# Seven products for eight in the key and value projections of a hybrid attention layer

## The chip, the cores and the metric

The kernel runs on the 8 cores of one Trainium2 chip. The metric is the device time in microseconds of the slowest core. Before the change the median of 3 runs is 763.67 us (760.62 to 766.76).

## What is computed

One layer of a streaming encoder in float32: D = 1024 features, 2048 tokens, feed-forward width 2816. Cut to what matters:

```python
h = rms_norm(x, attn_norm_g)
proj = einsum('bsd,de->bse', h, w_in)            # seven groups of 512 columns
qd, kd, vd, qr, fr, ir, gr = split(proj)
qd = rms_norm(qd per head of 64, q_norm_g) * 64**-0.5
kd = rms_norm(kd per head of 64, k_norm_g)
od = diff_attention(qd, kd, vd, lam)             # 4 heads, 2 softmax maps each, block-causal in chunks of 64
od = rms_norm(od, subln_g) * (1 - lam_init)
orr = hgrn2(silu(qr), 1 - f, ir, log f = log_sigmoid(fr))    # S_t = diag(f_t) S_{t-1} + k_t v_t^T
orr = rms_norm(orr, hgrn_norm_g) * silu(gr)
x = x + concat(od, orr) @ w_out
h = rms_norm(x, ffn_norm_g)
x = x + (silu(h @ w_gate) * (h @ w_up)) @ w_down
```

## The kernel before, in words

**Division.** Each core owns 256 of the 2048 tokens and sees all 8 blocks of 256: block 0 is its own, blocks 1 to 7 are the others, and masks make the order causal. So each core projects keys and values of all 2048 tokens itself, and queries, receptance (RQ) and gate of its own block alone. There is no traffic between cores.

**Numbers.** A float32 operand is split in two: ScalarE writes a rounded copy (high), VectorE the difference (low). A product of two operands is then three matmuls for each slab of 128 contraction rows: high x high, high x low and low x high, all into one PSUM bank of 128 x 512.

**Stage 1**, `project_own_and_keys`, computes the projections. Its work is a list of 38 units. A unit is one weight group for one tile of 128 tokens: 8 slabs x 3 = 24 matmuls of 128 x 512 (`unit`). The order is keys and values of blocks 0 and 1, the queries, and then keys and values of blocks 2 to 7, with RQ behind block 2 and the gate behind block 3. Raw x and weights come in pieces of 512 KB into a ring (`pieces_at`, the loads of SP). ScalarE (`split_high`) and VectorE (`split_low`) split them in the order of the units; both queues run strictly in the order in which the loop over units writes them. `sum_squares` needs the squares of x (ScalarE), folded by POOL, for the row norms. A key or query tile is normalised head by head: Square and Sqrt on ScalarE, a sum, a reciprocal and a scaling on VectorE (`finish`), four transposes on TensorE (`turn_norm`), and a split of the result (`norm_high`, `norm_low`). Then SP stores it to DRAM in four pieces (`store_norms`). Value tiles are scaled by ScalarE and stored.

**Stage 2**, `mix_tokens`, runs through the 8 blocks in 16 slots each. A slot holds a quarter of a forget or input projection (`quarter`), one bank of 512 scores (`score`) for one query tile of one head (2 maps x 4 banks for each), and the transposes and products with values of the tile before. The keys are loaded back from DRAM. VectorE masks a bank of scores and takes its maximum (`mask_scores`), ScalarE takes the exponentials, VectorE combines the two maps (`combine`), TensorE turns the combined weights (`turn_weights`) and weighs the values. The gated recurrence stands between them; POOL makes its level masks once and does part of its products later.

SP enters stage 2 like this: it waits for the products on block 6, loads the masks, waits for most keys' stores and the row norms, loads the queries, stores values and the last two key tiles, waits for every split and then loads keys.

**Stage 3**, `feed_forward`, does the output projection and the feed-forward part. Four of its weight pieces are loaded ahead of a wait for the end of the masking and weighing, the others behind it.

Stage 1 takes TensorE to about 245 us, stage 2 to about 520, and stage 3 the rest.

## Time and profile before

| | before |
|---|---|
| median of 3 runs | 763.67 us (760.62 to 766.76) |
| profiled execution | 761.8 us, span 760.1 |
| instructions, matmuls and transposes of TensorE | 11125, 4388 |
| TensorE matmul (PE) | 739.3 us, 97% |
| TensorE weight load (PEld) | 637.2 us, 84% |
| VectorE (DVE) | 397.2 us, 52% |
| ScalarE (ACT) | 350.8 us, 46% |
| GpSimd (POOL) | 102.9 us, 14% |
| HBM | 152 GB/s over the span |

The profile is of one execution, taken on the slowest core (core 7; the spans of the eight cores are 751.2 to 760.1 us). The span is the time between the first and the last recorded instruction; 1.7 us of the execution lie outside. A percentage is busy time over the span. Matmuls overlap, so the time that one costs is read from the distance of their starts. A wait of an engine is put down to the instruction that released it.

### The profile page before, as it was taken

What the parts mean: (1) busy time and instruction counts of PE and PEld (TensorE: products, weight loads), DVE (VectorE), ACT (ScalarE), POOL (GpSimd) and SP (SyncE); (2) the same over time, 40 slices, a digit from 0 to 9 for tenths busy, and PEclk for the clock granted to TensorE, in tenths of its full rate; (3) what the DMA queues carried; (4) which work ended last, traced back from release to release, by engine and by line L of the source; (5) the groups of instructions that cost most, each with busy time, mean ns of one, the idle gap of its engine ahead of it and who ended that gap; (6) DMA issues with size and microseconds to landing.
All of it is one profiled execution on the core that took longest, in us unless ns stands there. A gap on an engine that the chain in (4) does not pass through costs nothing.

```text
span 760.1 us, 11125 instructions; the slowest of 8 cores (751.2 to 760.1 us)
## 1 busy us (share of the span) xinstructions
PE 739.3 (97%) x4388; PEld 637.2 (84%) x4388; DVE 397.2 (52%) x613; ACT 350.8 (46%) x479; POOL 102.9 (14%) x94
## 2 busy tenths in 40 slices
PE   3999999999999999999999999999999999999998
PEld 2887898888888888989898989899788888888886
DVE  4563746374264346282836454453964564566441
ACT  5545645553424346263535353555753552345330
POOL 3200220232210970010211111000100000000000
PEclk9999999999999999999999999999999999889899
DMA  9376567555086837354553546282965756673801
GB/s 257 106 172 164 140 150 209 111 167 139 2 227 180 224 115 222 78 145 119 133 123 114 154 106 182 61 235 77 307 174 152 202 145 175 182 214 113 282 1 55
DMA packets 67731, 116.21 MB, mean 153 GB/s; under 512 B 5056, under 2 KB 32960, under 8 KB 67680
## 3 DMA queue, kind: packets, MB, share of 16 engines
q1 hardware_dynamic: 67632, 115.37, 55.2%
q8 instruction: 35, 0.57, 0.3%
q0 software_dynamic: 48, 0.13, 0.1%
q14 instruction: 16, 0.13, 0.1%
HBM read 99.76 MB, written 15.73 MB: 152 GB/s over the span
## 4 chain that ended last, share of the span: by engine, by line
PE 52%; DVE 1%; ACT 1%; issue 1%; ACTq 0%; DVEq 0%
PE ff_prod L1889 6%; PE ff_prod L1887 6%; PE ff_prod L1888 6%; PE ff_prod L1851 4%; PE ff_prod L1853 3%; PE ff_prod L1852 3%; PE mix_prod L1220 3%; PE mix_out L1288 3%; PE mix_prod L1221 3%; PE mix_prod L1222 2%; PE mix_prod L1227 2%; PE mix_prod L1229 2%; PE mix_prod L1228 2%; PE mix_state L1298 1%; PE mix_turned L1272 1%; PE mix_scores L1244 1%
## 5 line engine op out<-in xcount | busy, mean ns | idle before, releaser
L1652 DVE TENSOR_TENSOR ff_w_lo<-ff_raw,ff_w_hi 128x1024 fp32r<-128x1024 f32 x74 | 87.8, 1230 | 25.6 <-ACT ff_w_hi L1553 25.0
L1553 ACT ACTIVATE ff_w_hi<-ff_raw 128x1024 fp32r<-128x1024 f32 x74 | 73.4, 1053 | 24.0 <-PE ff_prod L1853 23.3
L1887 PE MATMUL ff_prod<-ff_w_hi,ff_h_hi 128*128 128x512 f32 (+1 forms) x192 | 75.0, 391 | 0.0
L1889 PE MATMUL ff_prod<-ff_w_hi,ff_h_lo 128*128 128x512 f32 (+1 forms) x192 | 74.6, 389 | 0.0
L1888 PE MATMUL ff_prod<-ff_w_lo,ff_h_hi 128*128 128x512 f32 (+1 forms) x192 | 74.4, 388 | 0.0
L1099 DVE CUSTOM_DVE_ANT_0 mix_expo<-mix_scores,mix_past_mask 128x512 f32<-128x512 f32 x48 | 33.1, 690 | 71.8 <-PE mix_scores L1245 71.8
L993 ACT ACTIVATE mix_wt<-mix_turned 128x512 f32<-128x512 f32 x32 | 19.2, 599 | 60.5 <-PE mix_turned L1272 60.4
L1889 PEld LDWEIGHTS ff_prod<-ff_w_hi,ff_h_lo 128*128 128x128 f32 x192 | 38.4, 200 | 6.7
L1888 PEld LDWEIGHTS ff_prod<-ff_w_lo,ff_h_hi 128*128 128x128 f32 x192 | 38.5, 201 | 6.6
L1887 PEld LDWEIGHTS ff_prod<-ff_w_hi,ff_h_hi 128*128 128x128 f32 x192 | 38.4, 200 | 6.5
L1099 DVE CUSTOM_DVE_ANT_0 mix_expo<-mix_scores,mix_own_mask 128x512 f32<-128x512 f32 x16 | 11.1, 691 | 51.3 <-PE mix_scores L1245 51.3
L1220 PE MATMUL mix_prod<-in_x_hi_past,in_w_b_hi 128*128 128x256 f32 x128 | 37.9, 296 | 0.0
L1220 PE MATMUL mix_prod<-in_x_hi_own,in_w_b_hi 128*128 128x256 f32 x128 | 37.6, 294 | 0.0
L1221 PE MATMUL mix_prod<-in_x_lo_own,in_w_b_hi 128*128 128x256 f32 x128 | 36.1, 282 | 0.0
L1221 PE MATMUL mix_prod<-in_x_lo_past,in_w_b_hi 128*128 128x256 f32 x128 | 36.1, 282 | 0.0
L1222 PE MATMUL mix_prod<-in_x_hi_past,in_w_b_lo 128*128 128x256 f32 x128 | 36.1, 282 | 0.0
L1222 PE MATMUL mix_prod<-in_x_hi_own,in_w_b_lo 128*128 128x256 f32 x128 | 36.1, 282 | 0.0
L1851 PE MATMUL ff_prod<-ff_w_hi,ff_f_hi 128*128 128x512 f32 x88 | 35.2, 400 | 0.0
L1853 PE MATMUL ff_prod<-ff_w_hi,ff_f_lo 128*128 128x512 f32 x88 | 35.1, 399 | 0.0
L1852 PE MATMUL ff_prod<-ff_w_lo,ff_f_hi 128*128 128x512 f32 x88 | 35.1, 399 | 0.0
L1576 ACT ACTIVATE ff_f_hi<-ff_turned 128x512 fp32r<-128x512 f32 (+1 forms) x12 | 6.2, 561 | 61.2 <-PE ff_turned L1842 61.2
L982 ACT ACTIVATE mix_expo<-mix_expo,all_neg_max 128x2048 f32<-128x2048 f32 x16 | 32.1, 2004 | 4.2 <-DVE all_neg_max L1108 4.1
(289 smaller groups left out, 1961.4 us busy)
## 6 DMA issues: line engine op xcount, KB each, us to landing
mix_keys<-keys SPq DMA_DIRECT2D x64, 256.0 KB, 4.7
proj_raw<-in_w_in SPq DMA_DIRECT2D x26, 512.0 KB, 8.0
ff_raw<-in_w_gate SPq DMA_DIRECT2D x22, 512.0 KB, 6.7
ff_raw<-in_w_up SPq DMA_DIRECT2D x22, 512.0 KB, 5.2
ff_raw<-in_w_down SPq DMA_DIRECT2D x22, 512.0 KB, 7.0
mix_v<-values SPq DMA_DIRECT2D x30, 256.0 KB, 4.3
proj_raw<-in_x_t SPq DMA_DIRECT2D x13, 512.0 KB, 7.0
keys<-proj_stage_hi SPq DMA_DIRECT2D x16, 256.0 KB, 3.6
```

The lines of the kernel that those rows point to most:

```text
L1099: nc.vector.tensor_tensor_reduce(out=expo[:, m, n * BANK:(n + 1) * BANK], in0=scores[k % 2][:], in1=mask, scale=1.0, scalar=2 * MASKED, op ...
L1220: pe.matmul(dst, wh[:, c, feat], xh[:, c, :], start=c == 0, stop=False)
L1221: pe.matmul(dst, wh[:, c, feat], xl[:, c, :], start=False, stop=False)
L1222: last = pe.matmul(dst, wl[:, c, feat], xh[:, c, :], start=False, stop=c == KS - 1)
L1553: nc.scalar.activation(w_hi[i % SPLITS][:], raw[i % RING][:], ACT.Copy).then_inc(hi_made, 1)
L1652: nc.vector.tensor_tensor(w_lo[i % SPLITS][:], raw[i % RING][:], w_hi[i % SPLITS][:].bitcast(F32), ALU.subtract).then_inc(lo_made, 1)
L1851: pe.matmul(out[:], hi[:, k, tok], wh[:, cols], start=first, stop=False)
L1852: pe.matmul(out[:], hi[:, k, tok], wl[:, cols], start=False, stop=False)
L1853: last = pe.matmul(out[:], lo[:, k, tok], wh[:, cols], start=False, stop=final)
L1887: pe.matmul(out, h_hi[:, k + m, tok], wh[:, m, :], start=k + m == 0, stop=False)
L1888: pe.matmul(out, h_hi[:, k + m, tok], wl[:, m, :], start=False, stop=False)
L1889: last = pe.matmul(out, h_lo[:, k + m, tok], wh[:, m, :], start=False, stop=k + m == KS - 1)
```

## The change

**Products.** Blocks 0, 1 and 2 are projected as before, in units of 24 matmuls. In blocks 3 to 7 the four units of a block (keys and values, two tiles) are replaced by seven products after Winograd's form of Strassen's scheme. The tokens are cut in two tiles of 128 (rows of A), the contraction in an upper and a lower half of 512 (columns of A, rows of B), and the two columns of B are the key and the value weights. A product is 4 slabs x 3 = 12 matmuls of 128 x 512, and seven of them are p1, p6, p7, p5, p2, p4, p3, in this order. p2 adds to p1's bank, p4 to p7's and p3 to p5's; VectorE adds the others together out of PSUM, five additions for a block, and ScalarE keeps a copy of p1.

**Operands.** The combinations of weights are made once, in steps 10 to 17, from the key and value weights loaded a second time by pairs of slabs (`w_pair`, a new input that holds the same numbers in another layout). They are made by VectorE, one of each slab by POOL, and split by ScalarE and VectorE (`pair_high`, `pair_low`, `subtract_pair`, `third_high`, `third_low`). The combinations of x are four POOL additions of 128 x 512 for a block (`combine_x`); squares are taken in quarters. The A operand of each product is split on its own (`a_high`, `a_low`), five or six products ahead from block 4 on, two or three ahead for the first products of block 3.

**Order.** The own block takes K, Q, V, RQ and gate in a row (10 jobs), then come blocks 1 and 2 (8 jobs, values first), then 35 products (jobs 18 to 52). Loads are placed by a small planner (`loads_at`): a piece goes to the ring slot whose holder is done first.

**The end of stage 1.** In block 7 the four quarters of the forget weights are split one for a product (steps 47 to 50), then the own x again (its two halves, steps 50 and 51), since its buffers held A operands. The four quarters of the input weights follow at the end of the products and inside the first block of stage 2, between the maskings of scores. The last key tile is turned, split and stored inside the first block of stage 2.

**Entry of stage 2.** SP waits for p2 of block 7, then loads queries, masks, four key banks, stores the last values, loads two more banks, stores the last key tile, loads the last banks. The last bank of both maps comes at the end of the first block's scores (`FIRST_SCORES`). POOL's level masks wait for the last split. Both gates of block 0 come ahead of its first exponential. In stage 3 four more loads stand ahead of the wait. Tiles in SBUF are allocated in another order.

The diff, cut to its core:

```diff
-    units = [(g, b, i) for g in (K, V) for b in range(2) for i in range(TT)] + [(Q, 0, i) for i in range(2)]
...
+    PRODUCTS = ("p1", "p6", "p7", "p5", "p2", "p4", "p3")
+    jobs = [(g, 0, i) for g in (K, Q, V, RQ, GATE) for i in range(2)]
+    jobs += [(g, b, i) for b in range(1, PLAIN + 1) for g in (V, K) for i in range(TT)]
+    jobs += [(p, b, 0) for b in SEVEN for p in PRODUCTS]
...
+    works_at[10] = [("pair", 0)]
+    works_at[11] = [("x", 2, 0), ("x", 2, 1)]
+    works_at[12] = [("pair", 1)]
+    works_at[13] = [("pair", 2)]
+    works_at[14] = [("sq", 3, 0), ("sq", 3, 1), ("pre", 3)]
+    works_at[15] = [("pair", 3), ("sq", 3, 2), ("a", 3, 0)]
+    works_at[16] = [("sq", 3, 3), ("t3", 0), ("t3", 1), ("a", 3, 1)]
+    works_at[17] = [("t3", 2), ("t3", 3), ("a", 3, 2)]
...
+    for n in range(job(4, 0), N):
+        step = max(n - 6, (21, 22, 22, 23, 23, 24, 25)[n - job(4, 0)] if n < job(5, 0) else 0)
+        works_at[step].append(("a", jobs[n][1], (n - FIRST) % NP))
...
+    for n, work in enumerate([("w", G_F, 0), ("w", G_F, 1), ("w", G_F, 2), ("w", G_F, 3), ("again", 0)]):
+        works_at[job(last, 1 + n)].append(work)
+    works_at[job(last, 5)].append(("again", 1))
+    works_at[N] += [("w", G_I, 0)]
+    works_at[N + 1] += [("w", G_I, k) for k in (1, 2, 3)]
...
+            def combine_x(b, step):
...
+                if step == 0:
...
+                    out = nc.gpsimd.tensor_tensor(s1_work, a21, a22, ALU.add)
+                elif step == 1:
...
+                    out = nc.gpsimd.tensor_tensor(s2_work, s1_work, a11, ALU.subtract)
+                elif step == 2:
...
+                    out = nc.gpsimd.tensor_tensor(a21, a11, a21, ALU.subtract)
+                else:
...
+                    out = nc.gpsimd.tensor_tensor(a12, a12, s2_work, ALU.subtract)
...
+            def a_high(work):
+                _, b, pos = work
+                k = a_index(b, pos)
+                if b > SEVEN.start:
+                    act.wait_ge(unit_done, job(b - 1, pos) + 1)
+                else:
+                    act.wait_ge(unit_done, FIRST if pos >= 3 else FIRST - 4)
...
+                nc.scalar.activation(a_place(pos)[0], a_source(b, pos), ACT.Copy).then_inc(a_hi, 1)
...
+            def a_low(work):
...
+                nc.vector.tensor_tensor(lo, a_source(b, pos), hi.bitcast(F32), ALU.subtract).then_inc(a_lo, 1)
...
+            def pair_low(work):
...
+                for n, (out, scalar, other_part) in enumerate(((b12, g0, b11), (b22, g1, b12), (b21, g1, b22))):
...
+                    nc.vector.scalar_tensor_tensor(out=out, in0=out, scalar=scalar, in1=other_part, op0=ALU.mult,
+                                                   op1=ALU.subtract).then_inc(pair_sum, 1)
+                for n, (src, hi, lo) in enumerate(pair_targets(work)):
+                    dve.wait_ge(pair_hi, 3 * k + n + 1)
+                    last = nc.vector.tensor_tensor(lo, src, hi.bitcast(F32), ALU.subtract)
...
+            def add_product(n, out, kept):
...
+                nc.vector.tensor_tensor(out, prod[bank_of(n)][:], kept, ALU.add).then_inc(added, 1)
...
+            def product(n):
+                p, b, _ = jobs[n]
+                pos = PRODUCTS.index(p)
+                wait_bank(n)
+                pe.wait_ge(a_lo, a_index(b, pos) + 1)
+                if b == SEVEN.start:
+                    pe.wait_ge(pair_lo, 2 * HALF if p == "p7" else HALF)
+                out, (ah, al), (bh, bl) = prod[bank_of(n)], a_place(pos), b_place(p)
+                for k in range(HALF):
+                    pe.matmul(out[:], ah[:, k, :], bh[:, k, :], start=k == 0 and p in ("p1", "p6", "p7", "p5"), stop=False, skip_group_check=True)
+                    pe.matmul(out[:], ah[:, k, :], bl[:, k, :], start=False, stop=False, skip_group_check=True)
+                    last = pe.matmul(out[:], al[:, k, :], bh[:, k, :], start=False, stop=k == HALF - 1, skip_group_check=True)
...
+    FIRST_SCORES = [(r, n) for r in range(2) for n in range(KEY_BANKS - 1)] + [(r, KEY_BANKS - 1) for r in range(2)]
...
-            sp.wait_ge(*before.x_past_units)
+            sp.wait_ge(*before.b21_free)
+            sp.wait_ge(*before.queries_stored)
+            load_queries(0)
             for qt in range(TT):
                 sp.dma_start(own_mask[:, qt, TB:BANK], key_mask[:, TB:BANK]).then_inc(mask_in, 16)
             sp.dma_start(past_mask[:], key_mask[:, BANK:SEQ]).then_inc(mask_in, 16)
             sp.wait_ge(*before.most_keys_stored)
-            sp.wait_ge(*before.row_rstd_made)
-            load_queries(0)
-            for store in before.store_last_values[:TT]:
+            sp.wait_ge(*before.t4_free)
+            for k in range(K_RING):
+                load_keys(k)
+            for store in before.store_last_values:
                 store(sp)
+            for k in range(K_RING, KEY_BANKS + 2):
+                load_keys(k)
             before.store_last_keys(sp)
-            sp.wait_ge(*before.splits)
-            for k in range(K_RING - 1):
+            for k in range(KEY_BANKS + 2, 2 * KEY_BANKS):
                 load_keys(k)
...
+                if b == 0:
+                    mask_scores(0, 0, 0)
+                    before.last_norm_low(dve)
...
+                    mask_scores(0, 0, 1)
+                    before.last_weights_low[0]()
+                    mask_scores(0, 0, 2)
+                    scale_gates(0, 0)
+                    mask_scores(0, 1, 0)
+                    before.last_weights_low[1]()
...
```

## Rows read from the trace of the kernel before

**Rows 1.** Waits of TensorE, whole span: who released it, us in total, times, longest.

```profile
PE proj_prod L594 <- DVE in_w_a_lo L426: 12.5, 1, 12.5
PE proj_prod L573 <- DVE proj_x_lo L420: 2.1, 1, 2.1
```

**Rows 2.** Windows by stage: busy us (instructions) of each engine, clock, DMA share, GB/s.

```profile
76.41:245.15 168.74, 168.74 (x813) 141.42 (x814) 87.24 (x126) 81.46 (x128) 33.61 (x31) 0.98 0.55 146
245.15:275.40 30.25, 29.34 (x175) 25.97 (x173) 13.26 (x25) 14.11 (x16) 28.77 (x20) 0.93 0.73 195
```

**Rows 3.** Timeline of TensorE, first matmuls: start and duration in us.

```profile
13.04 0.63 PE L595 MATMUL proj_prod<-in_w_a_lo,in_x_hi_own 128*128 128x512 f32 x1
...
17.73 0.60 PE L594 MATMUL proj_prod<-in_w_a_hi,in_x_hi_own 128*128 128x512 f32 x1
...
27.72 0.39 PE L573 MATMUL proj_prod<-in_w_a_hi,in_x_hi_past 128*128 128x512 f32 x1
...
32.94 0.39 PE L575 MATMUL proj_prod<-in_w_a_hi,in_x_lo_past 128*128 128x512 f32 x1
```

**Rows 4.** Groups by form, 0 to 245 us: busy us, mean ns; idle before.

```profile
L426 DVE SCALAR_TENSOR_TENSOR in_w_b_lo<-proj_raw,in_w_b_hi 128x512 fp32r<-128x512 f32 x32 | 22.3, 740 | 3.7 <-ACT in_w_b_hi L343 2.5
L343 ACT ACTIVATE in_w_b_hi<-proj_raw 128x512 fp32r<-128x512 f32 x32 | 20.4, 710 | 0.2
...
L443 DVE RECIPROCAL in_rstd_bc<-proj_rms_bc 128x256 f32<-128x256 f32 x8 | 14.0, 1753 | 1.2
...
L314 POOL TENSOR_TENSOR all_attended<-all_attended 128x512 f32<-128x512 f32 x8 | 12.5, 1567 | 156.6 <-ACT all_attended L326 156.6
...
L466 DVE SCALAR_TENSOR_TENSOR proj_norm<-proj_prod,all_rstd,proj_head_rrms 128x512 f32<-128x512 f32 x9 | 6.8, 751 | 0.3
...
L316 POOL TENSOR_TENSOR all_score<-all_score 128x256 f32<-128x256 f32 x8 | 6.2, 776 | 0.6
...
L461 DVE TENSOR_REDUCE proj_head_sum<-proj_norm 128x8 f32<-128x512 f32 x9 | 6.2, 685 | 6.2 <-ACT proj_norm L373 6.2
```

**Rows 5.** Timeline of POOL and VectorE, 14 to 23 us.

```profile
14.07 2.33 POOL L314 TENSOR_TENSOR all_score<-all_score 128x512 f32<-128x512 f32 x1 [5.07 <-ACT all_score L326]
...
15.90 2.19 DVE L426 SCALAR_TENSOR_TENSOR in_w_a_lo<-all_rv,proj_raw,in_w_a_hi 128x512 fp32r<-128x512 f32 x2 [0.64 <-ACT in_w_a_hi L343]
...
21.51 1.23 DVE L420 TENSOR_TENSOR in_x_lo_past<-all_rq,in_x_hi_past 128x1024 fp32r<-128x1024 f32 x1 [1.13 <-ACT in_x_hi_past L334]
```

**Rows 6.** Waits of the helpers, 0 to 260 us.

```profile
ACT proj_stage_hi L360 <- DMA keys<-proj_stage_lo: 10.5, 2, 5.3
...
DVE proj_head_rrms L464 <- ACT proj_head_rms L375: 7.2, 18, 0.9
...
DVE proj_head_sum L461 <- ACT proj_norm L373: 6.2, 6, 2.1
```

**Rows 7.** Timeline of the entry of stage 2, SP's issues and TensorE.

```profile
235.69 2.75 SPq L835 DMA_DIRECT2D mix_q_lh<-queries  x2
...
239.79 1.34 SPq L269 DMA_DIRECT2D keys<-proj_stage_hi  x2
241.17 2.75 SPq L269 DMA_DIRECT2D keys<-proj_stage_lo  x2
...
250.44 0.48 PE L1244 MATMUL mix_scores<-mix_keys,mix_q_hl 128*128 128x512 f32 x1 [0.82 <-issue]
...
264.09 0.43 PE L1245 MATMUL mix_scores<-mix_keys,mix_q_lh 128*128 128x512 f32 x1
...
270.92 0.62 PE L1272 MATMUL mix_turned<-all_ident,mix_expo 128*128 128x128 f32 x3
```

**Rows 8.** DMA, 230 to 262 us: KB each, median us to landing.

```profile
mix_keys<-keys SPq DMA_DIRECT2D x10, 256.0 KB, 6.1
...
keys<-proj_stage_lo SPq DMA_DIRECT2D x2, 256.0 KB, 6.9
```

**Rows 9.** Timeline of POOL, 290 to 345 us.

```profile
333.55 2.86 POOL L917 TENSOR_TENSOR all_rq<-all_rq,mix_rf 128x1024 f32<-128x1024 f32 x1 [52.40 <-PE mix_fill L1331]
```

More of the change, by code:

```diff
@@ new lines, in project_own_and_keys @@
+    order = [p for w in works for p in pieces_of(w)]
+    releases = [p for w in works for p in released_after(w)]
+    plain = [w for w in works if w[0] in ("x", "w", "again")]
+    pairs = [w for w in works if w[0] == "pair"]
+    released_at, released_by = {}, {}
+    for n in range(-1, N + 2):
+        for w in works_at[n]:
+            for piece in released_after(w):
+                released_at[piece], released_by[piece] = n + (w[0] == "a"), w
+    usable_until = {RING: 3, RING + 1: 7, RING + 2: 5, RING + 3: job(3, 5) - 1}
@@ new lines, in project_own_and_keys @@
+    slots = [[] for _ in range(2 * RING)]
+    loads_at = {n: [] for n in range(-1, N + 2)}
+    step = -1
+    for piece in order:
+        first = min(k for k, w in enumerate(works) if piece in pieces_of(w))
+        gone = [works.index(released_by[s[-1]]) if s else -1 for s in slots]
+        free = [r for r in range(2 * RING) if released_at[piece] <= usable_until.get(r, N + 1) and gone[r] < first]
+        taken = min(free, key=lambda r: gone[r])
+        if slots[taken]:
+            gone = released_at[slots[taken][-1]]
+            step = max(step, gone - (gone > FIRST))
+        slots[taken].append(piece)
+        loads_at[step].append(piece)
```

1007 lines of the change are left out of this document (646 added, 361 removed).

## The prediction, made before the result was known

> **What bounds the kernel now.** I read the waits of TensorE first, because the page gives TensorE 97% of the span. In the whole span it waits only twice for more than a microsecond: 12.5 us for the first weights, and 2.1 us at 74 us, where a token block had been split late [rows 1]. So TensorE's order is the time, and an edit counts only by the matmuls that it takes away and by the waits that it puts into that order. The windows by stage say the same: from 76.41 to 245.15 us, the rest of the first stage, TensorE is busy for all 168.74 us, while VectorE is busy for 87.24 and ScalarE for 81.46 [rows 2]. There is slack on the helpers, about half. The windows also show that in 245.15 to 275.40, the entry of the second stage, TensorE just fits: 29.34 of 30.25 us [rows 2].
>
> The price of a matmul is read from the timeline as spacing, not as duration, since matmuls overlap: 24 matmuls of 512 columns start at 27.72 to 32.94 us, so one takes (32.94 - 27.72)/23 = 0.227 us [rows 3].
>
> **The change, part by part.**
>
> *Seven products.* A past block costs 4 units of 24 matmuls = 96 now, and 7 products of 12 = 84 then. Five blocks save 60 matmuls, 60 x 0.227 = 13.6 us, all on the path. No other matmul is added: the transposes and the sums of squares stay as many as they were. Term: -13.6.
>
> *The wait at 74 us* goes, because x of blocks 1 and 2 is loaded during the own block. Term: -2.1 [rows 1]. What is late next is the third part below.
>
> *Steady state, blocks 3 to 7.* TensorE needs 84 x 0.227 = 19.1 us for a block, about 20.7 with transposes and sums. VectorE gets seven splits of 512 wide operands at 0.74 (5.2), five adds out of PSUM at 0.75 (3.8), two normalisations of 0.685 and twice 0.75 (4.4) and the reciprocal of 1.75: 15.1 us. ScalarE gets 18 passes of 512 at about 0.7 (four squares, seven splits, one copy of the first product, two value scalings, four in the normalisations) and some roots: about 14. POOL gets seven folds of 0.78 and four combinations of 1.57: 11.7 [rows 4]. Each fits, and from block 4 on the operands are split five or six products ahead, some 14 us. So I cost these additions at nothing; the cover is TensorE's 20.7 us per block, and if VectorE needs more than that, every microsecond above it is paid five times.
>
> VectorE and POOL do slow each other. At 14.07 POOL's first fold took 2.33 us, and two weight splits of VectorE from 15.90 took 2.19 together where two take 1.48 [rows 5]. In that stretch about 1 us of VectorE time went to 2.7 us of POOL work, although both were dense. At that rate a block's 11.7 us of POOL, met by splits that fill a quarter of the time, costs VectorE 1 to 2 us: about 17 of 20.7. The Trainium skill, "SBUF — State Buffer", section "Who interferes with whom", says more: a VectorE instruction with two SBUF inputs and a GpSimd one that reads SBUF exclude each other, and the later one blocks until the first is done. This speaks against the change, which puts such instructions on both engines in every product; rows 5 agree in kind, and by the rule taken to its end each split would wait for a whole POOL pass, which is the second rival.
>
> *The way in.* The own block now takes K, Q, V, receptance and gate in a row, each with a fresh weight matrix, and blocks 1 and 2 must cover the making of the seven operand sets. TensorE comes to the fourth product of block 3 after 16 units of 5.45, three products of 2.7 and some 5 us of transposes and sums from 27.72 on, at about 128 us. VectorE is done with the first weights and begins on past x at 21.51, after 1.13 us of idle time [rows 5], so it has 106 us. Its work until then: four matrices of 8 x 0.74 (23.7), 24 passes for the pairs (17.8), 8 for the third combination and the first splits (5.9), four halves of x of 1.23 (4.9), eight normalisations of 2.2 (17.5), four reciprocals of 1.75 (7.0), six passes for receptance and gate (4.5): 81 us [rows 4, 5]. Without waits that fits. But its queue runs in order with ScalarE's: a normalisation waits 1.0 and 0.4 us for ScalarE (eight times, 11), the first store of keys holds ScalarE for about 5 [rows 6], and I estimate 13 for the sigmoids, the pairs and the squares at a ScalarE pass or two each, and 3 for POOL. 81 + 32 = 113, some 7 late if no wait overlaps another. Bounds: 0 (the waits overlap) and 14 (they are half as long again, and TensorE waits at the bank releases too). A pass of ScalarE and one of POOL often end together, so I take 4. Term: +4.
>
> *The way out.* This is what I trust least, so it goes as one chain. S is the end of the last product; before, S was 245.15 [rows 2], the first score came at 250.44, and the transposes of the combined weights began at 270.92, S + 25.8 [rows 7]. In the last block VectorE splits four forget quarters (1.5 each) and two halves of own x again (1.23 each) between the adds and two normalisations, and each waits for ScalarE's half. A quarter costs ScalarE 1.4 ahead of VectorE's 1.5 [rows 4], and the last products end at S - 5.4, S - 2.7 and S. Followed through the queues, the last quarter is split at S - 1.3, the second half of x at S + 1.9, the fourth product's add at S + 2.6, and the keys of the first tile are normalised at S + 3.5. TensorE's transposes of those keys stand in front of stage 2, so it idles until then. SP has the load of the last input quarter ahead of everything of stage 2, and that load waits for the slot that the second half of x frees, at S + 1.9. Behind it stand the queries (the two issues from 235.69 alone took 2.75 us [rows 7]), the masks and the first keys, so the first key is issued at about S + 7 and lands 6 us later [rows 8]: the first score at S + 13 where it was S + 5.3. The last key tile is split low behind the first mask, S + 15; its four stores take 1.34 + 2.75 = 4.1 us to issue [rows 7] and must land, and then be loaded again, before the last two scores. At the start of stage 2 loads and stores landed 6.1 and 6.9 us after issue with full queues [rows 8], so the reload is in by S + 26 with quiet queues (3 us to land, 4 to load) and S + 31 with full ones. From the last score (1.9 us after that one) to the transposes it is 270.92 - 264.09 = 6.8 us, as before [rows 7]. That gives S + 35 to S + 40 against S + 25.8: 9 to 14 lost. Putting the last bank of both maps at the end of the first scores gives the chain about 4 us more room, but the chain is longer by more. Bounds: +3 (VectorE on time and SP freed before S) and +15. I take 9, the end with quiet queues, since the input weights are in by then. Term: +9.
>
> *At no cost.* POOL's level masks start only after the input weights, some 20 us later; POOL was idle for 52.4 us before it was next needed at 333.55 [rows 9], which covers that. Four loads of stage 3 are moved ahead of a wait; since TensorE has no wait over a microsecond there [rows 1], I count no gain.
>
> **Sum.** -13.6 - 2.1 + 4 + 9 = -2.7 us. The profiled execution took 761.8 us (span 760.1), so 759.1; the median of the runs, 763.67, is 1.9 above that execution, so the forecast for the median is 761.
>
> **The rivals.**
>
> *The helpers keep up* (faster). The waits of the way in overlap (+1 instead of +4) and the way out costs 4, near its lower bound: -10.7, so 753. For it: VectorE and ScalarE are half idle in the stage now [rows 2], and 81 us of work fit 106. Against it: the entry of stage 2 had no room even before [rows 2], and the new chain has two more hops.
>
> *POOL makes VectorE the bound in blocks 3 to 7* (slower). Place: the seven splits of each block against POOL's folds and combinations. If each split waits for a whole POOL pass of 1.57 us, a block takes VectorE 15.1 + 11.0 = 26.1 us against 20.7, 27 us over five blocks. It decides from half a pass per split on (20.6 us); at three quarters it costs 2.7 per block, 13 in all: 761 + 13 = 774, and at a whole pass 788. For it: rows 5. Against it: most VectorE passes there read PSUM, and POOL is busy little more than half of the time.
>
> *The clock falls in the new waits* (slower by less than 1%). After the idle time at the start TensorE's matmuls were (17.73 - 13.04)/11 = 0.426 us apart [rows 3], nearly twice the later 0.227, so by the ratio at the 1.2 GHz level; 13 of them cost 13 x 0.2 = 2.6 us. With two gaps of over 3 us on the way out it would be +5: 766. The Trainium skill, "TensorE: Matmul & The Clock Gate", section "What's actually happening", makes idling the reason for the lower level; the start of this trace agrees, and no row here has a middle-sized gap.
>
> That the change does less than it says is excluded: 84 matmuls against 96 stand in the code.
>
> **Chances.** Forecast 0.40 (761), clock 0.11 (766), helpers keep up 0.32 (753), VectorE the bound or a way out beyond its bound 0.17 (772 and more). About 1%, 7.6 us, is what a measurement can tell from no change: faster than 756.0 has 0.32, within 0.51, slower than 771.3 has 0.17. The range: all terms at their gain end give 763.7 - 15.7 + 0 + 3 = 751, all at the other end 763.7 - 15.7 + 14 + 15 = 777, and the second rival 774 to 788; leaving out about one in ten at the slow end, 751 to 774. The forecast's own range is 756 to 768.
>
> **What would show it.** The number of 512-column matmuls falls by 60 and their spacing stays at 0.227. TensorE's waits by line: the one of 2.1 us gone; waits of the fourth product of block 3 for the low split (way in); waits in front of the first keys' transposes, of the first score and of the seventh for DMA (way out), about 9 us in all. No wait in products of blocks 4 to 6. I am wrong if the waits of stage 2's entry are under 5 us, if products of the steady blocks wait for VectorE, or if the spacing changes.

## The result, and the profile after

The kernel with the change takes 780.11 us (median of 4 runs, 779.15 to 782.80); the kernel before took 762.40 beside it (median of 4, 760.62 to 766.76). The ratio is 1.0215, 95% interval 1.0117 to 1.0313: slower by more than 1%, and whether by 2% stays open. The forecast was 761 (751 to 774).

The engines' busy times on the page after (core 0, span 778.7 us):

```profile
PE 734.5 (94%) x4328; PEld 630.7 (81%) x4328; DVE 460.1 (59%) x693; ACT 376.4 (48%) x544; POOL 139.3 (18%) x134
```

The 60 matmuls are gone (4388 to 4328), and VectorE has 63 us more to do. TensorE was busy for 97% of the span and is now for 94%, so the place to look is its waits; the view names the releaser, the sum in us, how often and the longest:

```profile
PE proj_prod L896 <- DVE in_w_b_hi L691: 12.7, 1, 12.7
PE proj_sums L881 <- POOL proj_folded_sq L483: 6.2, 1, 6.2
PE proj_turned L430 <- DVE proj_norm L769: 5.1, 1, 5.1
PE mix_turned L1694 <- DVE mix_expo L1524: 3.6, 2, 1.8
PE mix_scores L1666 <- issue: 3.4, 1, 3.4
PE mix_scores L1666 <- DMA mix_keys<-keys: 2.9, 2, 1.7
PE proj_turned L430 <- DVE all_state L769: 2.8, 2, 2.2
```

Where two waits stood [rows 1] there are now a group in front of block 3 (the folded squares, 6.2) and one at the entry of stage 2 (5.1, 3.4, 2.9, 3.6).

Three marks on TensorE's timeline cut the loss into parts: S, the end of the last product; F, the first score; T, the first transpose of combined weights. They are given as medians over cores, in us:

| | S | F - S | T - S | T | T to the end |
|---|---|---|---|---|---|
| before | 241.3 | 4.6 | 25.0 | 266.5 | 489.2 |
| after | 240.2 | 16.7 | 42.3 | 283.1 | 488.0 |

In some executions the cores of a die, or some of them, show a lower granted clock and take longer: a fifth run of the changed kernel (842.66 us) and one of e16 (843.65) are left out for that, and the marks are medians over the other cores of a run, in e17 and e18 over one die alone, while before and after keep all eight.

All is lost by T: 283.1 - 266.5 = 16.6 us in the median, against 17.7 between the times of the slowest cores, and nothing behind it. S should have come 13.6 earlier for 60 matmuls fewer and came 1.1 earlier, so the way in cost 12.5. The way out cost 42.3 - 25.0 = 17.3. The cut between the two is fair to about 1 us, as eight transposes of block 7's two key tiles, which came ahead of S before, now come behind it.

**The way in.** VectorE's timeline on core 0 (start, duration, then in brackets the idle time before and its releaser):

```profile
95.55 1.74 DVE L695 TENSOR_TENSOR in_x_lo_mine<-proj_raw,in_x_hi_mine 128x1024 fp32r<-128x1024 f32 x1 [2.24 <-ACT in_x_hi_mine L555]
100.86 3.49 DVE L722 SCALAR_TENSOR_TENSOR proj_raw<-proj_raw 128x512 f32<-128x512 f32 x3 [3.57 <-ACT proj_raw L581]
...
119.67 4.42 DVE L722 SCALAR_TENSOR_TENSOR proj_raw<-proj_raw 128x512 f32<-128x512 f32 x3
124.02 1.75 DVE L726 TENSOR_TENSOR in_w_a_lo<-proj_raw,in_w_a_lo 128x512 fp32r<-128x512 f32 x1
125.70 1.21 DVE L726 TENSOR_TENSOR in_w_b_lo<-proj_raw,in_w_b_lo 128x512 fp32r<-128x512 f32 x1
126.83 1.20 DVE L726 TENSOR_TENSOR proj_t<-proj_raw,proj_t 128x512 fp32r<-128x512 f32 x1
128.31 1.20 DVE L706 TENSOR_TENSOR in_x_hi_other<-proj_raw,in_x_hi_other 128x512 fp32r<-128x512 f32 x1 [0.28 <-DVE proj_t L726]
```

Between 83 and 118 us it waits again and again for ScalarE. When the last pair of slabs comes, at 119.67, its passes take 1.2 and more where the same passes of the other pairs (L726) took 0.68; the first operand of block 3 is split at 128.31. POOL's timeline shows the combinations of x in the same stretch, slower too once the two meet:

```profile
118.84 1.30 POOL L496 TENSOR_TENSOR all_attended<-proj_raw 128x512 f32<-128x512 f32 x1
120.22 1.62 POOL L499 TENSOR_TENSOR all_gate<-all_attended,proj_raw 128x512 f32<-128x512 f32 x1
121.92 1.62 POOL L502 TENSOR_TENSOR proj_raw<-proj_raw 128x512 f32<-128x512 f32 x1
123.51 1.71 POOL L517 TENSOR_TENSOR all_gate<-proj_raw 128x512 f32<-128x512 f32 x1
```

TensorE stands still from 123.92 to 130.14. Within this wait its granted clock falls to the lower level, and the first product of block 3 still runs at it. Windows of core 0 (length; busy us and instructions of PE, PEld, DVE, ACT, POOL; granted clock; DMA share; GB/s):

```profile
128.00:130.00 2.00, 0.00 (x0) 0.00 (x0) 1.72 (x3) 2.00 (x5) 1.70 (x2) 0.50 0.46 74
134.00:136.00 2.00, 2.00 (x6) 1.52 (x6) 1.85 (x3) 1.69 (x4) 0.00 (x0) 0.50 0.94 291
138.00:140.00 2.00, 2.00 (x12) 1.63 (x11) 1.44 (x4) 1.88 (x6) 0.74 (x1) 1.00 0.44 153
180.00:240.00 60.00, 60.00 (x281) 49.77 (x280) 46.73 (x63) 31.22 (x59) 24.01 (x22) 1.00 0.46 139
```

The instruction counts take in what only reaches into a window. On the timeline the matmuls of that product start 0.426 us apart from 132.87 to 136.28 us, at 0.50, the level of 1.2 GHz, and 0.227 apart from 137.01 on, at 1.00. From 180 us to S, in blocks 5 to 7, TensorE is never idle.

**The way out** on core 0, where S is 242.5: SP's issues, VectorE and TensorE.

```profile
238.84 6.94 SPq L450 DMA_DIRECT2D proj_raw<-in_w_in  x4
245.90 0.35 SPq L1230 DMA_DIRECT2D mix_q_hl<-queries  x1
...
249.64 3.54 SPq L1227 DMA_DIRECT2D mix_keys<-keys  x4
...
262.99 1.29 SPq L401 DMA_DIRECT2D keys<-proj_stage_hi  x2
264.32 2.05 SPq L401 DMA_DIRECT2D keys<-proj_stage_lo  x2
270.12 0.80 SPq L1227 DMA_DIRECT2D mix_keys<-keys  x2
```

```profile
242.70 1.22 DVE L695 TENSOR_TENSOR in_x_lo_other<-proj_raw,in_x_hi_other 128x1024 fp32r<-128x1024 f32 x1
244.14 1.23 DVE L695 TENSOR_TENSOR in_x_lo_other<-proj_raw,in_x_hi_other 128x1024 fp32r<-128x1024 f32 x1 [0.22 <-DVE in_x_lo_other L695]
245.59 0.69 DVE L750 TENSOR_TENSOR all_gate<-proj_prod,all_score 128x512 f32<-128x512 f32 x1 [0.22 <-DVE in_x_lo_other L695]
...
246.74 0.75 DVE L769 SCALAR_TENSOR_TENSOR proj_norm<-proj_prod,all_rstd,proj_head_rrms 128x512 f32<-128x512 f32 x1
```

```profile
247.54 1.12 PE L430 MATMUL proj_turned<-all_ident,proj_norm 128*128 128x128 f32 x4 [5.07 <-DVE proj_norm L769]
...
258.78 0.48 PE L1666 MATMUL mix_scores<-mix_keys,mix_q_hl 128*128 128x512 f32 x1 [3.45 <-issue]
...
274.40 0.50 PE L1666 MATMUL mix_scores<-mix_keys,mix_q_hl 128*128 128x512 f32 x1 [1.67 <-DMA mix_keys<-keys]
...
277.78 0.50 PE L1666 MATMUL mix_scores<-mix_keys,mix_q_hl 128*128 128x512 f32 x1 [1.26 <-DMA mix_keys<-keys]
...
285.80 0.55 PE L1694 MATMUL mix_turned<-all_ident,mix_expo 128*128 128x128 f32 x3 [1.79 <-DVE mix_expo L1524]
```

VectorE splits own x ahead of the add and the normalisation of the last block's keys, so TensorE's transposes wait 5.07. The first key is issued at S + 7.2. The last key tile is stored from 262.99, S + 20.5, and loaded again at 270.12; the scores that need it start at 274.40 and 277.78, and T is 285.80, 22.8 us after the issue of the store.

### The profile page after: what moved, and what is told of

It is laid out like the page before. It is cut to its first block, busy times and chain, and to the rows that moved or that the text cites. A ratio compares the mean times of both kernels' runs of the same rounds, so it can differ in the third digit from the quotient of the medians.

```text
span 778.7 us, 11415 instructions; the slowest of 8 cores (764.0 to 778.7 us)
## 1 busy us (share of the span) xinstructions
PE 734.5 (94%) x4328; PEld 630.7 (81%) x4328; DVE 460.1 (59%) x693; ACT 376.4 (48%) x544; POOL 139.3 (18%) x134
## 4 chain that ended last, share of the span: by engine, by line
PE 51%; DVE 1%; ACT 1%; issue 0%; ACTq 0%; DVEq 0%
PE ff_prod L2319 6%; PE ff_prod L2317 6%; PE ff_prod L2318 6%; PE ff_prod L2281 3%; PE ff_prod L2283 3%; PE ff_prod L2282 3%; PE mix_prod L1642 3%; PE mix_out L1710 3%; PE mix_prod L1643 2%; PE mix_prod L1644 2%; PE mix_prod L1649 2%; PE mix_prod L1651 2%; PE mix_prod L1650 2%; PE mix_state L1722 1%; PE mix_turned L1694 1%; PE mix_scores L1666 1%
## 5 line engine op out<-in xcount | busy, mean ns | idle before, releaser
L1642 PE MATMUL mix_prod<-in_x_hi_other,in_w_b_hi 128*128 128x256 f32 x128 | 39.3, 307 | 0.0
L1642 PE MATMUL mix_prod<-in_x_hi_mine,in_w_b_hi 128*128 128x256 f32 x128 | 37.8, 295 | 0.2 <-DVE in_x_lo_mine L1462 0.2
L1643 PE MATMUL mix_prod<-in_x_lo_other,in_w_b_hi 128*128 128x256 f32 x128 | 37.5, 293 | 0.0
L1644 PE MATMUL mix_prod<-in_x_hi_other,in_w_b_lo 128*128 128x256 f32 x128 | 37.5, 293 | 0.0
L1644 PE MATMUL mix_prod<-in_x_hi_mine,in_w_b_lo 128*128 128x256 f32 x128 | 36.1, 282 | 0.0
L1643 PE MATMUL mix_prod<-in_x_lo_mine,in_w_b_hi 128*128 128x256 f32 x128 | 36.1, 282 | 0.0
```

The source lines that it names most:

```text
L1642: pe.matmul(dst, wh[:, c, feat], xh[:, c, :], start=c == 0, stop=False)
L1643: pe.matmul(dst, wh[:, c, feat], xl[:, c, :], start=False, stop=False)
L1644: last = pe.matmul(dst, wl[:, c, feat], xh[:, c, :], start=False, stop=c == KS - 1)
```

## Experiments

Times of whole runs differ by chip (the kernel before took 748 to 755 us on three of the chips used here, against 762.40 above), and S, F and T carry the comparison, against after's 240.2, 16.7 (F - S), 42.3 (T - S) and T of 283.1. T - S differs between the cores of one run, after from 39.9 to 47.0, so a difference of 1 us between two medians says little. "In" is the sum of TensorE's waits from 90 us to S: 9.1 after, 0 before.

Theories for the way in: the sum of squares stands too early (e1); POOL's passes slow VectorE (e2); the clock (e5); VectorE and ScalarE get to the pairs too late (e6, e9). For the way out: SP's order (e3), VectorE's order (e4, e7), the keys' place among the products (e8), the bytes on the queues (e17, e18).

**e1, the sum of block 3 one job later.**

```diff
-    SUMMED_AFTER = {10: 1, 14: 2, 17: 3, ...}
-    ROOTS_AT = {0: 0, 10: 1, 14: 2, 18: 3, ...}
+    SUMMED_AFTER = {10: 1, 14: 2, 18: 3, ...}
+    ROOTS_AT = {0: 0, 10: 1, 14: 2, 19: 3, ...}
```

> The sum of squares of block 3 stands behind the first product of block 3 instead of in front of it (the roots a step later). Theory: VectorE is late with everything there (in the changed kernel it splits the last weight pair at 128.0 and the first operand at 129.5 us), so the first product waits for these in the sum's place: a wait of some 5 us stays, and the total moves by less than 2 us. Rival: the wait of 6.2 us is the sum's own, made by POOL's late folds of squares alone; then TensorE runs on, the wait falls below 1 us and the low clock behind it goes too: about -9 us.

The wait changes its name and keeps its length (waits of TensorE):

```profile
PE proj_prod L967 <- DVE in_x_hi_other L706: 6.1, 1, 6.1
```

S 241.9, in 10.6. The releaser named was only the last of several late helpers; the place of the sum is not the cause.

**e2, three of POOL's combinations of block 3 on 2 columns.**

```diff
+                if b == SEVEN.start and step < 3:
+                    a11, a12, a21, a22, s1_work, s2_work = (v[:, 0:1, 0:2] for v in (a11, a12, a21, a22, s1_work, s2_work))
```

> POOL's first three combinations of x for block 3 work on 2 columns instead of 512, so that POOL does next to nothing from 118.8 to 123.5 us; block 3's keys and values are therefore not those of the reference. Theory: VectorE is slowed by POOL there; its nine passes from 119.7 to 129.5 us, 1.2 us and more apiece, fall to about 0.7 each, the wait in front of block 3 shrinks from 6.2 by 3.5 to 4.5 us, and the total by 4 to 6. Rival: the passes are long because VectorE waits for ScalarE's halves in its queue order and POOL plays no part; then they stay above 1 us apiece and the wait shrinks by 1 us at most.

VectorE's timeline on core 0, against 119.67 to 128.31 above:

```profile
118.95 3.41 DVE L729 SCALAR_TENSOR_TENSOR proj_raw<-proj_raw 128x512 f32<-128x512 f32 x3
122.28 0.68 DVE L733 TENSOR_TENSOR in_w_a_lo<-proj_raw,in_w_a_lo 128x512 fp32r<-128x512 f32 x1
...
124.44 0.86 DVE L713 TENSOR_TENSOR in_x_hi_other<-proj_raw,in_x_hi_other 128x512 fp32r<-128x512 f32 x1 [0.28 <-DVE proj_t L733]
```

The passes are back at 0.68, and from the first of them to the first operand it takes 5.5 us where it took 8.6: the slowing by POOL is shown, with some 3 us. But S is only 1.9 earlier (238.3, in 7.9), since the squares and their folds are still late and TensorE waits 5.7 for them.

**e5, matmuls on zeros in the two waits**, to hold the clock up.

```diff
+                if n == FIRST - 1:
+                    wait_bank(FIRST)
+                    keep_busy(prod[bank_of(FIRST)], 12)
+                if n == N - 1:
...
+                    keep_busy(turned[k % 2], 10)
```

> TensorE gets work to do in its two longest waits: 12 matmuls of 256 columns (ones by zeros) behind the last product of block 2, in front of the sum of squares of block 3, and 10 in front of the transposes of the first of the last two key tiles, into banks that are overwritten next. Theory: the half clock behind these waits comes from TensorE's idling; with the waits filled the granted clock stays at 1.00 where it was 0.50 for some 6 us at either place, S (end of the last product) comes some 3 us earlier and T (first transpose of combined weights) 5 us earlier, at undisturbed cores against a median S of 240 and T of 283. Rival: the low clock belongs to the stretch, whatever TensorE does in the wait; then the granted clock falls as before and S and T stay or grow by the filler that does not fit in the wait.

A window that showed 0.50 after, and TensorE's waits:

```profile
134.00:136.00 2.00, 2.00 (x12) 1.71 (x11) 1.48 (x4) 1.22 (x3) 0.32 (x1) 1.00 0.97 303
```

```profile
PE proj_prod L967 <- issue: 2.3, 2, 1.5
PE proj_sums L881 <- POOL proj_folded_sq L483: 2.1, 2, 1.4
```

The clock stays up, and S is 240.8 and T 283.7, no earlier: at full clock TensorE catches up with the helpers and waits in other places. The low clock cost nothing as long as a helper was late.

**e6, the pairs and the squares of block 3 earlier in the helpers' queues.**

```diff
-    works_at[12] = [("pair", 1)]
-    works_at[13] = [("pair", 2)]
-    works_at[14] = [("sq", 3, 0), ("sq", 3, 1), ("pre", 3)]
+    works_at[11].append(("pair", 1))
+    works_at[12] = [("pair", 2)]
+    works_at[14] = [("pair", 3), ("sq", 3, 0), ("sq", 3, 1)]
...
```

> The weight pairs are combined earlier: pair 1 behind block 2's x in step 11, pair 2 in step 12, pair 3 in step 14, and POOL's combinations of block 3's x behind its squares (step 15). Nothing else is moved. Theory: VectorE stands idle for some 10 us between 83 and 118 because its work is tied to later steps, and is then slowed by POOL; with pair 3 done by about 120 us the wait of 6.2 in front of block 3 falls below 2, the half clock behind it with it, and S comes 5 to 8 us earlier (232 to 235 on undisturbed cores). Rival: the loads of the pairs into the ring hold the order (a pair takes two slots), so pair 3 is no earlier than before and S moves by less than 2.

On core 0 the wait before block 3 fell to 3.46, but one of 2.03 came ahead of it, at 112 us, for a key normalisation that now stood behind a pair, and products waited again behind it; in 11.9, S 242.7. The cover was not free there.

**e9, one more plain block**: `PLAIN = 3`, the schedule moved by a block. It costs 12 matmuls, 2.7 us.

> Block 3 is projected in units of 24 matmuls too, and only blocks 4 to 7 in seven products: 12 matmuls or 2.7 us more for TensorE, one block less of split operands and additions for VectorE, and one block more of cover for the weight combinations. Theory: on the way in VectorE is behind, in work and in its waits for ScalarE, by what TensorE then waits; with the cover the waits before S (9 us, median of the cores) fall below 2, and S goes from 240 to 231 or 232. Rival: VectorE is the bound of every block with seven products, also later; then the waits only move to blocks 4 and 5 and S stays above 238.

In fell to 5.8, S to 238.4: what remains is a chain of helpers, ScalarE behind POOL's folds and VectorE behind ScalarE (timelines of core 4):

```profile
145.18 0.63 ACT L546 ACTIVATE all_attended<-proj_raw 128x512 f32<-128x512 f32 x1 [3.10 <-POOL proj_folded_sq L487]
```

```profile
146.37 1.94 DVE L741 TENSOR_TENSOR in_w_a_hi<-all_score,in_w_a_hi 128x512 fp32r<-128x512 f32 x2 [4.22 <-ACT in_w_a_hi L595]
```

The folds stand behind three combinations in POOL's queue, ScalarE waits for the buffer that they free, and VectorE for ScalarE.

**e12, as e9 with the squares ahead of the combinations**, and the sum of block 3 after job 16.

```diff
+    works_at[17] = [("sq", 4, 0), ("sq", 4, 1)]
+    works_at[18] = [("sq", 4, 2), ("sq", 4, 3), ("pre", 4)]
...
+    SUMMED_AFTER = {10: 1, 14: 2, 16: 3, 21: 4, ...}
```

> As the run with block 3 in units of 24 matmuls, but the squares of block 4 come one to two steps earlier and POOL's three combinations behind them. In that run ScalarE waited 3.1 us for a fold that stood behind POOL's combinations, VectorE 4.2 us for ScalarE, and TensorE 1.4 and 2.9 us for both. Theory: what is left of the way in is this order; the two waits go and S falls from 238.4 to 233 or 234. Rival: VectorE's own work at the entry of the products sets S; then the waits come back at other places and S stays above 237.

Those waits went, but the sum now came too early and waited 7.8; S 241.5. That was this edit's own misplacement, so it settles nothing about the squares.

**e3, SP issues three of the four input quarters behind the first keys.**

```diff
-                    load(piece)
+                    if piece not in LATE:
+                        load(piece)
...
+            before.late_loads()
```

> SP issues the loads of the last three input quarters behind the first four key banks of stage 2 instead of in front of its queries. S is the end of the last product, T the first transpose of combined weights; T - S is 43 us in the changed kernel. Theory: SP's order holds the entry back; the first key is issued 5 to 6 us earlier, the wait of 3.5 us in front of the first score goes, and T - S falls to about 37. Rival: the DMA queues are full there (keys landed 8.3 us after issue), so earlier issues land no earlier, and T - S falls by less than 2.

F - S 13.7 and T - S 39.7: 3.0 us gained at the first score and 2.6 of the 17.3 at T. M, the first forget product behind the transposes of the keys, stays at S + 5.8 (before, S - 0.2): VectorE's part of the chain is untouched.

**e4, the forget quarters and own x split earlier in block 7.**

```diff
-        works_at[job(last, 1 + n)].append(work)
-    works_at[job(last, 5)].append(("again", 1))
+        works_at[job(last, (1, 1, 2, 2, 3, 4)[n])].append(work)
```

> In the last block the four forget quarters are split two for each of the second and third product, and own x beside the fourth and fifth, instead of one quarter for each of four products and x behind them. Theory: VectorE's order makes the wait of 5.1 us in front of the first keys' transposes and holds SP's last load back; the wait falls below 1.5 us, SP comes to stage 2 some 4 us earlier, and T - S falls from 43 by 5 to 8. Rival: the way of the last key tile through DRAM sets T whatever stands in front; then the 5.1 goes, the waits for the last keys grow by as much, and T - S changes by less than 2.

M comes at S + 1.0 and T at S + 39.1, but a product now waits 2.5 for its PSUM bank, as the adds stand behind the splits, and S is 244.1. T is 282.1: paid back in the same block.

**e7, e3 and the last key tile split ahead of the first masking.**

```diff
-                    mask_scores(0, 0, 0)
                     before.last_norm_low(dve)
+                    mask_scores(0, 0, 0)
```

> As in the run with SP's three late loads behind the first four key banks, and VectorE splits the last key tile in front of the first mask instead of behind it. Theory: the last key tile's way through DRAM sets T; its split moves from 260 to about 254, its stores from 263 to 256, and T - S falls from 38.6 to 34 or 35 (median). Rival: the stores wait in SP's queue behind the second set of keys, which wait for the first scores; then T - S stays at 38.

T - S 39.2 against e3's 39.7, no difference that the spread of the cores lets count. The split alone is not what holds the store.

**e8, e7 with the products of keys first.**

```diff
-    PRODUCTS = ("p1", "p6", "p7", "p5", "p2", "p4", "p3")
+    PRODUCTS = ("p1", "p6", "p7", "p2", "p4", "p5", "p3")
```

> As the run before it, and the products of a block come in the order p1, p6, p7, p2, p4, p5, p3, so that both key tiles are finished one product earlier. Theory: the keys' normalisation starts 2.7 us earlier against S, the wait in front of the first transposes falls from 5.1 below 2.5, and T - S falls by 3 to 5 more, to about 31. Rival: VectorE is the bound of the tail (four forget quarters, two halves of own x, five additions), so the order of the products changes only which of its passes is late; T - S stays within 1.5 of the run before it.

F - S is 4.6 and T - S 29.5, nearly the values before, as expected, but T - S misleads here. p3 adds to p5's bank and now follows p5 at once, so in every block it waits for p5's add; the sixth wait is p4's for p7's add in block 7 (waits of TensorE, core 0):

```profile
PE proj_prod L970 <- DVEq L755: 17.2, 6, 6.8
```

The longest of them stands in block 7, right in front of S. The first product of block 7, p3's wait and T on core 0:

```profile
231.56 0.48 PE L970 MATMUL proj_prod<-in_w_b_hi,in_x_hi_other 128*128 128x512 f32 x1
...
258.13 0.80 PE L970 MATMUL proj_prod<-proj_b,in_x_lo_mine 128*128 128x512 f32 x1 [6.77 <-DVEq L755]
...
293.56 0.55 PE L1698 MATMUL mix_turned<-all_ident,mix_expo 128*128 128x128 f32 x3 [0.86 <-DVE mix_expo L1528]
```

Block 7 starts 31 us ahead of S here and 20.2 ahead of it in e7 and after. From its start to T it takes 60.7 us against e7's 59.4 and after's 62.5: the early keys gained nothing at T, and the waits only moved S towards it. S is 261.2 and T 290.8.

**e10 and e11, e9 with e7** (`PLAIN = 3`, late input quarters, the key tile first); e11 also gives the low halves of own x to POOL.

```diff
+                    nc.gpsimd.tensor_tensor(lo, raw_of(work), hi.bitcast(F32), ALU.subtract).then_inc(again_lo, 1)
```

> The run before it, with SP's three late loads behind the first four key banks and the last key tile split in front of the first mask. If way in and way out are separate losses, S is that of the run before it and T - S 38, as with these two edits alone: T about 270. Rival: the way out gives back what the way in gains, since the keys of the last block and its loads come no earlier; then T - S grows above 42 and T stays near 280.

> The run before it, with the low halves of own x, split again in block 7, made by POOL (idle there) and not by VectorE: 2.5 us less for VectorE in front of the last two keys' normalisation. Theory: VectorE's queue makes the wait of 5.1 us in front of the first keys' transposes; it falls below 3 and T - S by 2 to 3. Rival: POOL takes some 3 us for each half, later than VectorE had them, and slows VectorE beside it; then TensorE waits for POOL there and T - S stays or grows.

The gains of e9 and e7 add up: T 278.3 and 277.7, from 283.1. M moves from S + 5.8 to S + 4.5 in e11, T - S stays at 39.6.

**e13, e7 with the keys issued ahead of the long mask**, waiting for stores up to block 5 only.

```diff
-    done.most_keys_stored = (norm_stored, 16 * 4 * (len(norm_jobs) // TT - 1))
+    done.most_keys_stored = (norm_stored, 16 * 4 * (len(norm_jobs) // TT - 2))
...
```

> The changed kernel with SP's three late loads behind the first keys and the early split of the last key tile, and now SP issues the first four key banks ahead of the large past mask and waits only for the stores up to block 5, which these banks hold. Theory: SP's order still sets the first score (S + 13); it comes at S + 9 or S + 10, and T - S falls from 38 to 35. Rival: the DMA queues are full from S - 5 to S + 15, so the first key lands no earlier for being issued earlier, and the first score stays at S + 12 or later.

F - S 12.6, T - S 38.3: each under 1 us less than in e7, within the spread.

**e14, e12's schedule, e13's way out and own x on POOL.**

> All of it together: block 3 in units of 24, squares first, SP's late loads behind the keys, the keys in front of the past mask, the last key tile split in front of the first mask, and the low halves of own x made by POOL. Theory: the losses of way in and way out are separate, so S is some 234 and T - S 35: T = 269, near the 266.5 of the kernel before, and the time within 1% of it. Rival: the entry of stage 2 is bound by its transfers, which start from the end of the stage whatever S is; then T stays above 275 and the time 1 to 1.5% above the kernel before.

F - S 10.8, T - S 39.2; four runs of 764.50 to 775.96 us, ratio 1.0263 (1.0150 to 1.0376). VectorE idles 5.2 us on core 0 in the chain of the last key tile, as its wait for the masks, one of which was issued late, stands ahead of the split.

**e15, e13 with that split ahead of the wait for the masks**, and the last key tile stored before the second keys are loaded.

```diff
+                    before.last_norm_low(dve)
...
-            for k in range(K_RING, KEY_BANKS + 2):
-                load_keys(k)
             before.store_last_keys(sp)
```

> The changed kernel with the keys in front of the past mask and three late loads behind them, and now VectorE splits the last key tile before it waits for the masks (in the run with all edits it stood idle for 5.3 us there, from 251 to 256.5, until the past mask had landed), and SP stores that tile in front of the second set of keys. Theory: T is set by the last key tile's way through DRAM, so T - S falls by about 5 from that of the run with the keys in front (37 to 39 on undisturbed cores), to 32 to 34. Rival: the second set of keys, now issued behind the stores, lands later and TensorE waits for it instead; T - S stays above 36.

The store comes at S + 13.2 where it was S + 21.5 after, and T follows it by 28.1 where it was 21.0: T - S 41.4. The reason is in TensorE's timeline (core 0):

```profile
254.33 0.47 PE L1668 MATMUL mix_scores<-mix_keys,mix_q_hl 128*128 128x512 f32 x1 [0.96 <-issue]
...
268.79 0.79 PE L1668 MATMUL mix_scores<-mix_keys,mix_q_hl 128*128 128x512 f32 x1 [5.59 <-DMA mix_keys<-keys]
```

The second set of keys now stands behind the stores. What one load gains on SP the next one loses.

**e16, everything together** on `PLAIN = 3`, with e15's order.

> All edits that helped: block 3 in units of 24 with block 4's last square a step earlier and POOL's combinations behind the squares, SP's late loads behind the keys, the keys in front of the past mask, the last key tile split ahead of the mask wait, own x's low halves by POOL, the fourth forget quarter a step earlier. Theory: S 233 to 235 and T - S 32 to 34 on undisturbed cores, so T 266 to 269, level with the kernel before (266.5); the time is within 1% of it. Rival: what is taken from one wait comes back at the next, since VectorE and the transfers are the bound of both places; T stays above 273 and the time 1% or more above the kernel before.

S 239.7, F - S 9.9, T - S 40.9; three runs of 764.02 to 766.92 us, ratio 1.0195 (1.0131 to 1.0259). No version beats the kernel before.

**e17 and e18, less traffic at the entry**: the loads of own x and of the input quarters are 32 KB instead of 512 KB, in after and in e15.

```diff
+                if piece[0] == "again" or piece[:2] == ("w", G_I):
+                    dst, src = dst[:, 0:1, 0:64], src[:, 0:1, 0:64]
```

> The changed kernel, but the loads of the four input quarters and of own x (the second time) bring 32 KB each instead of 512 KB, about 2.9 MB less between 230 and 260 us; the gated part of the own block is therefore not that of the reference. No order and no instruction of an engine is changed. Theory: the transfers of the entry are the bound of the way out; keys and masks land earlier and T - S falls from 42 by 5 or more. Rival: the order in SP's and VectorE's queues is the bound, so T - S stays within 2 of 42.

> The same thin loads in the kernel with SP's new order and the last key tile split ahead of the masks, where TensorE waited 5.6 us for the second set of keys and T - S stayed at 41. Theory: with the transfers gone the order can pay: T - S falls to 32 or less. Rival: the chain of the last key tile (split, stores, their landing, loads, their landing) is a matter of latency, not of bytes; then T - S stays at 38 or more.

2.9 MB less (10.5 against 13.3 MB from 225 to 285 us on core 0; before, 10.9 on that core) bring T - S on the same four cores from 42.3 to 38.9 in e17 and from 39.1 to 37.5 in e18. In e17 the gain lies ahead of the last key tile's store, which comes at S + 18.2; from there to T it takes 20.8 us, as after (21.0). So some 2 to 3 of the 17.3 us are bytes, and the rest stays without them.

## Why the forecast was wrong

- **The matmuls: right.** 60 fewer at the same spacing (seventeen from 238.23 to 241.85 us in 3.62, 0.226 apart): -13.6.
- **The wait at 74 us: right for the profiled core, mis-sized for the median.** It was 2.1 there, 1.8 to 2.3 on cores 2, 3 and 6, and 0 on the other four, so the median had 0.9 to gain.
- **Steady blocks at no cost: right for blocks 5 to 7.** TensorE is busy for 60.00 of 60 us from 180 to 240, VectorE for 46.73, which is 16 of each 20.7, within the 15 to 17 forecast. The rival "POOL makes VectorE the bound" had the mechanism right in kind (e2) and the place wrong: it struck once, in front of block 3, where both were dense. Here POOL's passes grew by 0.3 to 0.4 and VectorE's by 0.5 to 1.1, less than a whole POOL pass of 1.3, so the second rival's whole pass for each split did not come. The Trainium skill, "SBUF — State Buffer", section "Who interferes with whom", calls the ports that the two share an exclusive lock, which a VectorE instruction with two SBUF inputs contends for with a GpSimd one that reads SBUF. The trace agrees that they get in each other's way, but not that one stands still for the other's whole instruction: in the 4.42 us from 119.67 VectorE ends three passes that take 3.41 in e2, while POOL's passes follow each other with less than 0.1 us between them.
- **The way in: the term was 4, the bound 14, measured 12.5.** The working of VectorE's queue held: from 21.5 to 128.3 us VectorE is busy for 76.6 us and idle for 30.2, against 81 and 32 forecast. What failed is the step from there to a price. It had one lateness of 7 at one place, the fourth product's low split, and halved it. The wait came ahead of the first product, where the sum of squares of block 3 needs POOL's folds (6.2 on core 0), the first product then ran at the lower clock, and block 4 waited 2.2 more for a key tile's normalisation at 163.78 us. Where e5 kept the clock up, e1 moved the sum or e6 moved the pairs, the lateness showed at another place, as the helpers were late together. Of its cause, e2 shows some 3 us at the first operand to be POOL's; e9 shows that a block more of cover takes 3.2 of the 9.1 us of waits away. The rest is the ping-pong of VectorE, ScalarE and POOL in order, seen in the timelines and argued, not taken apart by a run that removes it.
- **The way out: the term was 9, the bound 15, measured 17.3.** The chain was named as it came: own x, p4's add, the first keys normalised at S + 3.5 (measured 246.74 - 242.47 = 4.3), the first key issued at S + 7 (S + 7.2). From there the step up to the last key tile's store failed: the keys landed after 8.3 us (median of the ten issues from 240 to 275 us), not 6, the first score came at S + 16.3, not S + 13, and the store, forecast from S + 15 on, came at S + 21.5. From the store to T it took 21.0 us, where the forecast has 20 with quiet queues and 25 with full ones, so that step held. The sum of S + 35 to S + 40 was S + 42.3. What makes the store late is taken apart only in part: e3 gains 2.6 by SP's order, and e17 prices the bytes at 3.4. e15 shows that a step moved ahead on SP delays another, and moving VectorE's work (e4, against after) or the keys themselves (e8, against e7) brought T no more than 1 us nearer to the start of block 7. What sets the rest stays open.
- **The clock, as a rival: right that it falls (to 0.50 in the waits), wrong that it costs.** e5 shows no gain from holding it up. The Trainium skill, "TensorE: Matmul & The Clock Gate", section "What's actually happening", makes idling the reason for the lower level, and these windows agree. While a helper sets the pace, its price in e5 is nothing.
- **The rival "the helpers keep up"** fell on both of its halves: 12.5 on the way in where it had 1, and 17.3 on the way out where it had 4.
- **At no cost: right** for POOL's masks (no wait on them) and for stage 3 (T to the end 489.2 before, 488.0 after).

Not tried: a plain last block with its keys first, which is meant to put the last key tile early without e8's bank waits. It needs other buffers for the weights. Whether it would pay stays open.

## What to carry to other kernels

A scheme that saves matmuls is paid at its edges: look at the first block, where the operands must be ready, and at the last, where its outputs come in another order; the steady state can be free and the sum still negative. When a queue of helpers is late, price the whole stretch until it has caught up, not the first wait, and expect the releaser's name to change when one wait is moved. Measure from more than one mark: e8 shortened T - S by 10 us against e7 and gained nothing at T, as the edit had moved S. That a result which goes through DRAM should be made first in the last block, not last, is not shown here.

## What the runs showed of the hardware

VectorE and POOL passes that meet slow each other, both of them: 0.68 to 1.2 and more on VectorE, 1.30 to 1.6 to 1.7 on POOL, and VectorE is back at 0.68 with POOL's work made thin (e2). The granted clock fell to 0.50 in a wait of 6.2 us, and 12 matmuls on zeros in that wait kept it at 1.00 without any gain in time (e5). From the issue of the last key tile's store to T it takes 21 to 24 us in most of these kernels, whether the store comes at S + 21.5 (after) or at S + 7.5 (e8), and 28 where other loads of keys queue behind it (e15); with 2.9 MB less in the queues it stays at 20.8 (e17).
